# Moving two weight-split steps past a Silu and past a decay mask in a two-block transformer kernel

**Profile.** One profiled execution on the slowest core, in us unless ns is written; L12 is line 12 of the kernel. 1 busy time (PEld: TensorE's weight loads), 2 busy tenths in 40 slices (PEclk: granted clock), 3 DMA queues, 4 the chain that ended last, 5 costly groups with the idle time before them and its releaser, 6 DMA issues.

```text
span 1203.1 us, 21573 instructions
## 1 busy us (share of the span) xinstructions
PE 1192.3 (99%) x9398; PEld 1161.4 (97%) x9398; DVE 821.4 (68%) x936; ACT 670.6 (56%) x799; POOL 11.0 (1%) x24
## 2 busy tenths in 40 slices
PE   9999999999999999999999999999999999999998
PEld 8999999999999999999999999999999998999886
DVE  7866676777655557776547658999986457677543
ACT  7643545677553454554445558889875445455442
POOL 0000000000000000000000000000000000000000
PEclk9999999999999999999999999999999999999999
DMA  9553545556565554556565646656455564455651
GB/s 325 169 166 106 157 149 157 152 152 182 182 197 181 176 169 150 191 191 212 175 189 176 188 127 208 177 175 193 149 184 181 170 210 156 147 175 188 227 197 48
DMA packets 202493, 210.73 MB, mean 175 GB/s; under 512 B 6540, under 2 KB 191244, under 8 KB 202400
## 3 DMA queue, kind: packets, MB, share of 16 engines
q1 hardware_dynamic: 199712, 200.30, 52.4%
q0 software_dynamic: 2112, 8.17, 2.5%
q10 hardware_dynamic: 576, 0.90, 0.2%
HBM read 208.25 MB, written 1.09 MB: 174 GB/s over the span
## 4 chain that ended last, share of the span: by engine, by line
PE 85%; DVE 9%; ACT 4%; issue 1%; DMA 0%; DVEq 0%; ACTq 0%
PE ps L246 69%; PE ps L2155 7%; PE ps L1666 5%; DVE w_lo L214 3%; DVE arena L1213 3%; PE ps L1715 1%; ACT w_hi L208 1%; DVE arena L1497 1%; PE ps L2115 1%; PE ps L1669 1%; PE ps L254 0%; DMA pcol<-in_params 0%; DVE arena L1513 0%; PE ps L2122 0%; DVE arena L1529 0%
## 5 line engine op out<-in xcount | busy, mean ns | idle before, releaser
L246 PE MATMUL ps<-x_hi,w_hi 128*128 128x256 f32 x2448 | 701.2, 286 | 0.2 <-DVE w_lo L214 0.2
L246 PE MATMUL ps<-x_hi,w_lo 128*128 128x256 f32 x2448 | 692.5, 283 | 0.0
L246 PE MATMUL ps<-x_lo,w_hi 128*128 128x256 f32 x2448 | 692.4, 283 | 0.0
L214 DVE TENSOR_TENSOR w_lo<-raw,w_hi 128x2048 fp32r<-128x2048 f32 x187 | 427.8, 2291 | 218.6 <-ACT w_hi L208 218.4
L246 PEld LDWEIGHTS ps<-x_hi,w_hi 128*128 128x128 f32 x2448 | 469.4, 192 | 4.3 <-issue 3.3
L246 PEld LDWEIGHTS ps<-x_lo,w_hi 128*128 128x128 f32 x2448 | 469.5, 192 | 0.7
L246 PEld LDWEIGHTS ps<-x_hi,w_lo 128*128 128x128 f32 x2448 | 469.4, 192 | 0.0
L208 ACT CAST w_hi<-raw 128x2048 fp32r<-128x2048 f32 x187 | 354.4, 1900 | 115.5 <-PE ps L246 71.2
L1666 PE MATMUL ps<-arena 128*128 128x256 f32 (+5 forms) x432 | 65.9, 339 | 0.5 <-DVE arena L1497 0.3
L246 PE MATMUL ps<-w_hi,x_hi 128*128 128x256 f32 x224 | 64.3, 287 | 0.0
L246 PE MATMUL ps<-w_lo,x_hi 128*128 128x256 f32 x224 | 63.3, 283 | 0.0
(11 more groups left out here) (241 smaller groups left out, 970.9 us busy)
## 6 DMA issues: line engine op xcount, KB each, us to landing
raw<-in_w_in SPq DMA_DIRECT2D x170, 512.0 KB, 4.7
raw<-in_w_ff SPq DMA_DIRECT2D x64, 512.0 KB, 4.5
raw<-in_w_up SPq DMA_DIRECT2D x32, 512.0 KB, 4.7
raw<-in_w_down SPq DMA_DIRECT2D x32, 512.0 KB, 4.6
raw<-in_w_mem_kv SPq DMA_DIRECT2D x16, 512.0 KB, 5.6
raw<-in_w_out SPq DMA_DIRECT2D x16, 512.0 KB, 4.5
raw<-in_w_ssm_proj SPq DMA_DIRECT2D x16, 512.0 KB, 4.6
raw<-in_w_x_proj SPq DMA_DIRECT2D x8, 512.0 KB, 4.1
```

The source lines that it names most:

```text
L214: nc.vector.tensor_tensor(w_lo[:, s], raw[:, s], w_hi[:, s].bitcast(FP32), ALU.subtract)\
L246: last = nc.tensor.matmul(dst, l, r, start=start and k == 0 and m == 0, stop=stop and k == nk - 1 and m == 2)
```

**Old kernel.**

| what | value |
|---|---|
| median of 3 runs | 1204.98 us (1204.9 to 1206.13) |
| the profiled execution | 1204.9 us, span 1203.1 us |
| TensorE matmul busy | 1192.3 us (99%) |
| VectorE busy | 821.4 us (68%) |
| ScalarE busy | 670.6 us (56%) |
| granted TensorE clock | 0.998 |
| chain that ended last | PE 85%, DVE 9%, ACT 4% |

**Computes.**

```python
# first block
qk = jax.nn.silu(_causal_conv(jnp.concatenate([ml_q, ml_k], axis=-1), conv_w[l], conv_b[l]))
...
sc = jnp.einsum('bhtd,bhsd->bhts', qc, kc) * w
...
y_ml = (_merge_heads(hm) * jax.nn.sigmoid(ml_o.astype(jnp.float32))).astype(dt)
...
# second block
xbc = jax.nn.silu(xbc)
...
decay = jnp.exp(jnp.where(tril, a_cs[..., :, None] - a_cs[..., None, :], -jnp.inf))
cb = jnp.einsum('bclgn,bcsgn->bcgls', cc, bc)
y_diag = jnp.einsum('bcghls,bcsghp->bclghp', cb[:, :, :, None] * decay, xd)
```

**Change tried.** On ScalarE, in mLSTM groups 1 to 3, the Silu on the convolution now stands ahead of the cast of one weight unit instead of behind it. On VectorE, in mixer group 1, the subtraction of one weight unit now stands ahead of the mask, as it does in groups 2 to 7; before, it stood behind it in group 1 alone.

```diff
@@ -680,8 +680,8 @@
                 mlstm_square(i - 1)
                 mlstm_norm(i - 1)
                 evac(U("mlstm", i, 2, 4), m_v)
-                split()
                 mlstm_silu(i)
+                split()
                 mlstm_gate(i - 1)
                 tables()
                 mlstm_out(i - 1)
@@ -1551,11 +1551,8 @@
 
             for i in range(1, 8):
                 ssm_inputs(i - 1)
-                if i > 1:
-                    split()
+                split()
                 ssm_mask(i - 1)
-                if i == 1:
-                    split()
                 if i > 1:
                     ssm_scale(i - 2)
                     ssm_low(i - 2)
```

More of the change, by code:

```diff
@@ L682, in _ @@
                 evac(U("mlstm", i, 2, 4), m_v)
+                mlstm_silu(i)
                 split()
-                mlstm_silu(i)
                 mlstm_gate(i - 1)
```

**Effect.** New time over old: 1.0057, so slower.

The changed kernel takes 1211.76 us (1211.74 to 1213.17, five runs) against 1204.97 us (1203.51 to 1206.13) for the kernel before. The ratio is 1.0057, with a 95% interval of 1.0047 to 1.0068: the change costs about 6.8 us. The profiled execution took 1211.82 us, with a span of 1210.0 us.

The account below looks back on a forecast made before the run. The prediction took TensorE, busy for 99% of the span, to set the time, with both edits only letting it run dry. It summed 1.4 + 2.1 = 3.5 us to 1208.5 us, between 1206.5 and 1211.5, with chance 0.83 of slower.

Parts of the forecast that it names:

- The Silu edit was put at 1.4 us: mLSTM: ScalarE idles about 1.5 us ahead of the cast; its following work comes about 1.4 us later, which reaches the end.
- the two earlier groups had enough slack: mLSTM groups before the last: they seem to have enough slack, so only the last group's 1.4 us counts.
- the predicted term: Last mLSTM group: the low half on the chain of waits comes later, and 1.4 us reach the end.
- The step that ScalarE loads Silu's table while Silu itself still waits: Last mLSTM group, ScalarE: table load from 289.6 to 290.9 us, Silu waiting until 292.4 us.
- The mask edit was put at 2.1 us: Mixer group 1: 2.8 us of TensorE idle time, less 0.7 us from later mask waits; net 2.1 us.
- The steps held: Mixer group 1: VectorE idles until 740.45, subtracts until 742.74, masks until 744.5; TensorE idles 2.8 us; later groups wait less.
- that last term: Later mixer groups: TensorE waited 1.1 us in all for the mask; arriving later, it gets 0.7 us back.
- The slow clock: TensorE: a lower granted clock after the gaps would add to the forecast time; no size given.
- The rival on the fast side: Silu ahead of the cast lets VectorE's steady loop lead TensorE, removing mask waits: near 1203.9 us; chance of faster 0.05.

**Why the prediction was too low.**

The prediction had the direction and, for each edit, the wait that costs, but not the loop by which the first edit's wait grows. It gave 3.5 us where 6.8 us came: 1211.76 us against an upper bound of 1211.5 us. Its terms, one by one:

**The Silu edit was put at 1.4 us and cost 3.6 us in waits; this is the main cause of the miss and the larger part of the outcome.** The prediction worked out the last group from the old trace, in which the convolution ended at 292.40 us and ScalarE would have been ready for Silu at 290.9, and said that the two earlier groups had enough slack. That step failed. With the edit in the last group alone, the kernel's TensorE was 1.42 us late, exactly the predicted term; with the edit in all three it was 3.6 us late. What was overlooked is that the edit closes a loop over the groups. Silu, gate, output, next cast, next low half, weights, division, convolution and next Silu each wait for the one before. Before the change, the cast in dispute ran beside the convolution and was no part of this loop, and Silu came only 0.4 us after the convolution's end in groups 2 and 3 (292.80 against 292.40 us in group 3), and 1.1 us after it in group 1 (239.38 against 238.29 us): that was all the slack there was. The edit puts the cast's 1.9 us into the loop, so by these numbers 1.9 - 1.1 = 0.8 us is lost in group 1 and 1.9 - 0.4 = 1.5 us in each of the others. The chain of waits now goes round from Silu to Silu in 28.14 us without one matmul in it, while TensorE's groups take 26.7 us. Each group after the first therefore falls some 1.4 us further behind: ScalarE's output copy comes 0.80, 2.24 and 3.66 us later in groups 1, 2 and 3. The slack that the prediction saw was real for the first group only: TensorE loses nothing there, 1.0 us behind the second and 2.6 us at the third. The step that ScalarE loads Silu's table while Silu itself still waits held: in group 3 of the changed kernel the load began at 290.75 us, Silu at 294.68.

**That it is the wait for the convolution, and not the later place of the cast, was shown by shortening the convolution.** With one of its taps left out in these groups (1.7 us less ahead of Silu), the edit kept in, Silu waited nowhere, TensorE was on time at the end of the mLSTM to within 0.1 us, and the kernel took 1.0008 (0.9999 to 1.0018) times what the kernel before took.

**The mask edit was put at 2.1 us and cost 2.4 us.** With the mask edit alone the kernel took about 1207.4 us at a mean granted clock of 0.998, against 1205.0 us before. The steps held: VectorE stood idle for 2.35 us until the cast, TensorE waited 2.7 us for the mask (2.8 forecast), and later masks were waited for less. Only that last term was off: 0.34 to 0.36 us came back, not 0.7, because it had been sized from the weight loads' total wait of 1.1 us, and those loads overlap the matmuls. The matmul starts themselves are the measure.

**The two costs add up.** At the same mean granted clock of 0.998, the changed kernel takes about 1210.94 us and the kernel before about 1204.97 us: 6.0 us, which is 3.6 + 2.4.

**The slow clock was named in the prediction but given no price.** It is the rest, 6.8 - 6.0 = 0.8 us. In the profiled execution the clock was at half, 1.2 GHz, behind the gap at 297.6 to 300.1 us, and 0.8 us of what that cost reached the end, since a later wait became shorter. How much the clock adds depends on the executions compared: of 22 later ones of the kernel before 12 ran at a mean clock of 0.999, the fastest in 1203.38 us, and of the 38 of the changed kernel on record none, the fastest in 1210.89 us at 0.998. Fastest against fastest it is 7.5 us, 6.0 of waits and 1.5 of slow clock. The Trainium skill, in "TensorE: Matmul & The Clock Gate", Part 1, says that a hardware monitor halves TensorE's clock when it has been idle and gives it back under load, with no level between, and that the same kernel can differ from run to run; the trace agrees, with 0.50 in the 2 us from 302 us in the full change and 1.00 in the same stretch with the Silu edit alone.

**The rival on the fast side did not come about.** It held that an earlier Silu would let VectorE get ahead of TensorE. Silu came earlier in no group but the first (238.38 against 239.38 us); in the next two it came 0.4 and 1.9 us later.

**What to carry to other kernels.**

When an engine's in-order work is swapped so that an instruction that waits comes ahead of one that doesn't, follow the wait once round the software pipeline, from the instruction to itself one group later, and compare that loop with the bottleneck's period; if it is longer, the delay grows with each group, and slack read from a single group does not bound the loss. Independent work (here a cast) belongs in front of a wait, where it fills the time: with the subtraction put in front of the mask it was the other way round, since there the subtraction was the one that had to wait for the cast. A gap of TensorE should also be priced with the chance of a slow clock behind it, which here cost 0.8 to 1.5 us behind gaps of 2.4 to 3.3 us between the starts of two matmuls.

**What the runs showed of the hardware that was not expected.**

A gap of TensorE of the same length can be followed by a slow clock or not. No matmul started from 297.6 to 300.1 us both in the full change (clock 0.50 behind it) and with the Silu edit alone (clock 1.00). None started for 2.9 us ahead of the first mask both with the mask edit alone (0.50) and in the full change, where it stayed at 1.00. Each fall cost 0.8 to 1.5 us. In the kernel before, executions at a mean granted clock of 0.999 took about 1203.5 us and those at 0.998 about 1205.0 us, and the profiled one of the latter has its slow stretch behind a wait of 2.9 us at about 1010 us (no matmul started from 1009.97 to 1013.25), which neither edit touches. With the Silu edit alone the same wait, from 1013.64 to 1016.92, was followed by the full clock in the profiled execution. What decides between the two is not shown.
